# First norm of a layer in half tiles, and the first values product by halves of the contraction

**Profiler page.** How to read it: one execution, slowest core, us unless ns; L and a number is a source line. 1 busy time by engine, 2 the same in 40 slices (tenths; PEclk the granted TensorE clock), 3 DMA queues, 4 the chain that set the end, 5 groups by cost and what they waited for, 6 DMA issues and landing times.

```text
span 1139.3 us, 14341 instructions
## 1 busy us (share of the span) xinstructions
PE 1098.3 (96%) x5816; PEld 754.1 (66%) x5816; DVE 567.2 (50%) x896; ACT 464.3 (41%) x742; POOL 0.2 (0%) x4
## 2 busy tenths in 40 slices
PE   7999999999998999989999999999999899999897
PEld 6998888888874444333379988888888744343432
DVE  6669574557554232212277676745666532322222
ACT  5676566565542011000166846656555501000000
POOL 0000000000000000000000000000000000000000
PEclk9999999999999999999999999999999999999999
DMA  9545444253759999999954344453255799999994
GB/s 373 194 148 204 155 160 155 82 207 148 274 241 400 422 406 429 429 426 429 421 199 182 142 155 148 170 200 119 104 219 224 322 400 386 418 425 429 427 428 196
DMA packets 23954, 313.13 MB, mean 275 GB/s; under 512 B 3152, under 2 KB 3280, under 8 KB 5456
## 3 DMA queue, kind: packets, MB, share of 16 engines
q1 hardware_dynamic: 23616, 312.22, 68.3%
q10 hardware_dynamic: 272, 0.00, 0.0%
HBM read 311.16 MB, written 1.05 MB: 274 GB/s over the span
## 4 chain that ended last, share of the span: by engine, by line
PE 81%; DMA 13%; DVE 3%; ACT 2%; issue 1%; SPq 0%; DVEq 0%; ACTq 0%
PE slot L634 36%; PE M L962 12%; DMA ring_down<-in_w_down 9%; PE slot L993 9%; PE slot L615 8%; DMA ring_up<-in_w_up 3%; PE slot L858 3%; PE slot L922 2%; PE M L816 1%; PE M L794 1%; PE M L765 1%; PE slot L938 1%; PE M L805 1%; PE M L739 1%; PE M L938 1%
## 5 line engine op out<-in xcount | busy, mean ns | idle before, releaser
L1380 DVE TENSOR_TENSOR w_lo<-ring,w_hi 128x1024 fp32r<-128x1024 f32 x199 | 239.1, 1221 | 153.2 <-ACT w_hi L1042 151.6
L1042 ACT ACTIVATE w_hi<-ring 128x1024 fp32r<-128x1024 f32 x200 | 207.9, 1054 | 99.8 <-PE slot L634 74.3
L634 PE MATMUL slot<-w_hi,hT_hi 128*128 128x512 f32 x512 | 205.3, 401 | 0.5 <-DVE hT_lo L1397 0.5
L634 PE MATMUL slot<-w_lo,hT_hi 128*128 128x512 f32 x512 | 199.8, 390 | 0.0
L634 PE MATMUL slot<-w_hi,hT_lo 128*128 128x512 f32 x512 | 199.5, 390 | 0.0
L993 PE MATMUL slot<-ring_down,arena 128*64 128x512 f32 x512 | 123.2, 610 | 12.4 <-DMA ring_down<-in_w_down 9.1
L962 PE MATMUL M<-ring_up,arena 128*64 128x512 f32 x256 | 112.7, 593 | 3.1 <-DMA ring_up<-in_w_up 3.1
L1804 DVE TENSOR_TENSOR arena<-arena,M 128x512 f32<-128x512 f32 x16 | 11.0, 688 | 205.8 <-PE M L962 205.8
L962 PE MATMUL M<-ring,arena 128*64 128x512 f32 x384 | 111.6, 594 | 0.0
L634 PEld LDWEIGHTS slot<-w_hi,hT_hi 128*128 128x128 f32 x512 | 96.2, 188 | 21.2 <-DVE hT_lo L1397 1.3
L634 PEld LDWEIGHTS slot<-w_lo,hT_hi 128*128 128x128 f32 x512 | 96.1, 188 | 20.6
(11 more groups left out here) (265 smaller groups left out, 1589.5 us busy)
## 6 DMA issues: line engine op xcount, KB each, us to landing
ring<-in_w_mix SPq DMA_DIRECT2D x48, 2048.0 KB, 8.0
ring_down<-in_w_down SPq DMA_DIRECT2D x32, 2048.0 KB, 16.4
arena<-in_w_gate SPq DMA_DIRECT2D x16, 2048.0 KB, 20.0
ring<-in_w_gate SPq DMA_DIRECT2D x16, 2048.0 KB, 17.2
ring_up<-in_w_up SPq DMA_DIRECT2D x16, 2048.0 KB, 17.5
ring<-in_w_up SPq DMA_DIRECT2D x8, 2048.0 KB, 21.3
ring_odd<-in_w_up SPq DMA_DIRECT2D x8, 2048.0 KB, 25.9
ring<-in_w_mix SPq DMA_DIRECT2D x8, 512.0 KB, 8.5
```

The costliest lines, as they stand in the source:

```text
L634: last = mm(o[:, t * 512:(t + 1) * 512], h[:, 2 * n + cc, t * P:(t + 1) * P], w[:, cc * 512:(cc + 1) * 512], start=n == cc == k == 0, stop ...
L1042: A(piece_of(w_hi, i), source(i), ACT.Copy).then_inc(hi_ready.sem, 1)
L1380: v.tensor_tensor(piece_of(w_lo, i), source(i), piece_of(w_hi, i), ALU.subtract)\
```

**Old kernel.**

| | before |
|---|---|
| median of 3 runs | 1143.33 us (1143.23 to 1143.77) |
| profiled execution: time, span | 1141.09 us, 1139.3 us |
| busy in the span: PE, PEld, DVE, ACT | 1098.3, 754.1, 567.2, 464.3 us |
| chain that ended last | PE 81%, DMA 13%, DVE 3%, ACT 2%, issue 1% |
| heads of the two layers | 5.5 to 15.1 us, 568.6 to 577.8 us |

**Task.**

```python
def rmsnorm(x, gain):
    xf = x.astype(jnp.float32)
    y = xf * lax.rsqrt(jnp.mean(xf * xf, axis=-1, keepdims=True) + RMS_EPS)
    return (y * gain.astype(jnp.float32)).astype(x.dtype)

def reference(x, ...):
    for l in range(DEPTH):
        h = rmsnorm(x, norm1_gain[l])
        x = x + mixer_block(h, ...)      # proj = h @ w_in[l] (1024 x 8720), three branches, gates, output
        h = rmsnorm(x, norm2_gain[l])
        x = x + moe_ffn(h, ...)          # 16 experts, top 2
    return x
```

**Modification.** The norm, the transposes and both parts of `hT` are made by half tiles (512 columns, four row blocks). The first product runs over its weight pieces 0 and 1 for tile 0, then for tile 1, and then over pieces 2 and 3 for each tile; before, it ran piece by piece, each for both tiles. The order of the weight splits among the other work of ScalarE and VectorE changes, as do the dummy products of TensorE, and the first small load of constants is issued ahead of the first tile of x.

```diff
--- before.py
+++ after.py
@@ -308,11 +308,12 @@
         br_hi_ready, br_lo_ready = Signal("br_hi_ready", 3), Signal("br_lo_ready", 3)
         mgT_ps = Signal("mgT_ps", 2)
         mg_hi_ready, mg_lo_ready = Signal("mg_hi_ready", 2), Signal("mg_lo_ready", 2)
-        hT_hi_ready = Signal("hT_hi_ready", NT)
+        hT_hi_ready = Signal("hT_hi_ready", 2 * NT)
+        norm1_half, hT_lo_half = Signal("norm1_half", NT), Signal("hT_lo_half", NT)
         taken = [Signal(f"taken{i}", JOBS // 2, BASE) for i in range(2)]
         dve_step = Signal("dve_step", 85)
         rms_sq, rms_sd = Signal("rms_sq", 2 * NT), Signal("rms_sd", 2 * NT)
-        xn_ready, rinv_ready = Signal("xn_ready", NT), Signal("rinv_ready", NT)
+        xn_ready, rinv_ready = Signal("xn_ready", 2 * NT), Signal("rinv_ready", NT)
         tr_half, hT_half = Signal("tr_half", NT), Signal("hT_half", NT)
         rw_ready, parts_ps, parts_sb = Signal("rw_ready", 1), Signal("parts_ps", NT), Signal("parts_sb", NT)
         zero_one_ready, group_known = sem("zero_one_ready"), Signal("group_known", 1)
@@ -396,9 +397,8 @@
         @block.sync
         def _(sp):
             x_tiles = x.rearrange("b (t p) d -> p (b t) d", p=P)
-            sp.dma_start(xs[:, 0, :], x_tiles[:, 0, :]).then_inc(x_in[0], 16)
             sp.dma_start(cst[:, 0:NFIRST], const[:, 0:NFIRST]).then_inc(consts_in, 16)
-            for t in range(1, NT):
+            for t in range(NT):
                 sp.dma_start(xs[:, t, :], x_tiles[:, t, :]).then_inc(x_in[t], 16)
 
             start = 0
@@ -559,10 +559,32 @@
                 def norm1_transposes(t):
 
                     o = open_slot(J_NORM1 + t)
-                    pe.wait_ge(xn_ready.sem, xn_ready.at(l, t + 1))
-                    for cc in range(DC):
-                        last = nc.tensor.transpose(o[:, cc * P:(cc + 1) * P], xn[:, t, cc * P:(cc + 1) * P], ident)
-                    last.then_inc(job_done.sem, 1)
+                    for half in range(2):
+                        pe.wait_ge(xn_ready.sem, xn_ready.at(l, 2 * t + half + 1))
+                        for cc in range(4 * half, 4 * half + 4):
+                            last = nc.tensor.transpose(o[:, cc * P:(cc + 1) * P], xn[:, t, cc * P:(cc + 1) * P], ident)
+                        last.then_inc((norm1_half, job_done)[half].sem, 1)
+
+                def first_values():
+
+                    o = slotp[J_VA % 2]
+                    for half in range(2):
+                        for t in range(NT):
+                            if half == 0:
+                                pe.wait_ge(hT_lo_half.sem, hT_lo_half.at(l, t + 1))
+                                if t == 1:
+                                    taken_wait(J_NORM1)
+                            else:
+                                taken_wait(J_NORM1 + t)
+                            for n in range(2 * half, 2 * half + 2):
+                                pe.wait_ge(lo_ready.sem, lo_ready.at(l, n + 1))
+                                for cc in range(2):
+                                    for k, (w, h) in enumerate(((w_hi, hT_hi), (w_hi, hT_lo), (w_lo, hT_hi))):
+                                        last = mm(o[:, t * 512:(t + 1) * 512], h[:, 2 * n + cc, t * P:(t + 1) * P],
+                                                  w[:, n, cc * 512:(cc + 1) * 512], start=n == cc == k == 0,
+                                                  stop=n == PIECES - 1 and cc == 1 and k == 2)
+                                if t == NT - 1:
+                                    piece_done(n, last)
 
                 def norm2_transposes(t):
 
@@ -627,8 +649,6 @@
                         pe.wait_ge(lo_ready.sem, lo_ready.at(l, i + 1))
                         hi, lo = w_hi[:, i % PIECES, :], w_lo[:, i % PIECES, :]
                         for t in range(NT):
-                            if j == J_VA and n == 0:
-                                taken_wait(J_NORM1 + t)
                             for cc in range(2):
                                 for k, (w, h) in enumerate(((hi, h_hi), (hi, h_lo), (lo, h_hi))):
                                     last = mm(o[:, t * 512:(t + 1) * 512], h[:, 2 * n + cc, t * P:(t + 1) * P],
@@ -641,16 +661,18 @@
                 if l == 0:
                     keep_busy(6)
                     pe.wait_ge(x_in[0], 16)
-                    keep_busy(8)
+                    keep_busy(6)
+                else:
+                    keep_busy(3)
                 pe.wait_ge(rms_sd.sem, rms_sd.at(l, 1))
-                keep_busy(5)
+                keep_busy(3)
                 norm1_transposes(0)
                 pe.wait_ge(rms_sd.sem, rms_sd.at(l, NT))
-                keep_busy(3)
+                keep_busy(1)
                 norm1_transposes(1)
                 pe.wait_ge(hT_hi_ready.sem, hT_hi_ready.at(l, 1))
-                keep_busy(3)
-                time_major(J_VA)
+                keep_busy(2)
+                first_values()
 
                 pe.wait_ge(par_in, 16 * l + 16)
                 if l == 0:
@@ -1069,11 +1091,14 @@
                     else:
                         act.wait_ge(x_add[t], start + BASE)
                     norm_stats(0, t)
-                split_ahead(J_VA, 1 - PIECES)
                 for t in range(NT):
-                    act.wait_ge(job_done.sem, job_done.at(l, J_NORM1 + t + 1))
-                    A(hT_hi[:, :, t * P:(t + 1) * P], slotp[t][:, :].rearrange("p (c t) -> p c t", c=DC), ACT.Copy)\
-                        .then_inc(hT_hi_ready.sem, 1)
+                    for half in range(2):
+                        ready = (norm1_half, job_done)[half]
+                        act.wait_ge(ready.sem, ready.at(l, (t if half == 0 else J_NORM1 + t) + 1))
+                        A(hT_hi[:, 4 * half:4 * half + 4, t * P:(t + 1) * P],
+                          slotp[t][:, half * 512:(half + 1) * 512].rearrange("p (c t) -> p c t", c=4), ACT.Copy)\
+                            .then_inc(hT_hi_ready.sem, 1)
+                    split_ahead(J_VA, 1 - PIECES + t)
                 split_ahead(J_VA, 0)
                 act.wait_ge(par_in, 16 * l + 16)
                 act.wait_ge(lam_abs.sem, lam_abs.at(l, 1))
@@ -1383,19 +1408,31 @@
 
                 if l:
                     low_parts[0] = 1
-                for t in range(NT):
-                    inverse_rms(0, t)
-                    if t == 0:
-                        dve.wait_ge(gain1_in, 16 * l + 16)
-                    v.scalar_tensor_tensor(out=xn[:, t, :], in0=xs[:, t, :], scalar=rinv[:, t:t + 1], in1=gain_b,
-                                           op0=ALU.mult, op1=ALU.mult).then_inc(xn_ready.sem, 1)
-                if l == 0:
-                    split_ahead(J_VA, 1 - PIECES)
-                for t in range(NT):
-                    dve.wait_ge(hT_hi_ready.sem, hT_hi_ready.at(l, t + 1))
-                    s = slice(t * P, (t + 1) * P)
-                    v.tensor_tensor(hT_lo[:, :, s], slotp[t][:, :].rearrange("p (c t) -> p c t", c=DC), hT_hi[:, :, s],
-                                    ALU.subtract).then_inc(taken[t].sem, 1)
+                def normed(t, half):
+                    cols = slice(half * 512, (half + 1) * 512)
+                    v.scalar_tensor_tensor(out=xn[:, t, cols], in0=xs[:, t, cols], scalar=rinv[:, t:t + 1],
+                                           in1=gain_b[:, cols], op0=ALU.mult, op1=ALU.mult).then_inc(xn_ready.sem, 1)
+
+                def first_hT_low(t, half):
+                    dve.wait_ge(hT_hi_ready.sem, hT_hi_ready.at(l, 2 * t + half + 1))
+                    part = hT_hi[:, 4 * half:4 * half + 4, t * P:(t + 1) * P]
+                    v.tensor_tensor(hT_lo[:, 4 * half:4 * half + 4, t * P:(t + 1) * P],
+                                    slotp[t][:, half * 512:(half + 1) * 512].rearrange("p (c t) -> p c t", c=4), part,
+                                    ALU.subtract).then_inc((hT_lo_half.sem, taken[t].sem)[half], 1)
+
+                inverse_rms(0, 0)
+                dve.wait_ge(gain1_in, 16 * l + 16)
+                normed(0, 0)
+                normed(0, 1)
+                inverse_rms(0, 1)
+                normed(1, 0)
+                first_hT_low(0, 0)
+                normed(1, 1)
+                split_ahead(J_VA, 1 - PIECES)
+                first_hT_low(0, 1)
+                first_hT_low(1, 0)
+                split_ahead(J_VA, 2 - PIECES)
+                first_hT_low(1, 1)
                 split_ahead(J_VA, 2 - PIECES)
                 dve.wait_ge(par_in, 16 * l + 16)
                 v.memset(xpad[:, :, 0:TAPS - 1], 0.0).then_inc(pad_ready.sem, 1)
```

**Effect.** New time over old: 0.9978, so close to no change.

The changed kernel takes 1140.47 us (median of 9 timings, 1139.40 to 1141.76) against 1143.33 us (9 timings, 1141.09 to 1144.34): a ratio of 0.9978, 95% interval 0.9968 to 0.9988. That is 2.5 us less, somewhere between 1.4 and 3.7.

What follows compares the result with a forecast made beforehand. TensorE was taken to bound the kernel, with only its own 48 matmuls running during the first values product. Gains of 0 us in layer 0 and 0.2 us in layer 1 gave 1143.1 us, range 1141.9 to 1144.3.

Steps and rivals of the forecast that it cites:

- The transposes start near 10.3 us, since there are four dummies fewer.: Head of layer 0: with 15 dummies instead of 19, tile 0's transposes start near 10.3 us instead of 11.62.
- What the earlier start wins in layer 0 a new wait for weight piece 1 gives back.: Layer 0, first product: starts 1.0 us earlier, waits about 1.1 us after six matmuls, ends near 26.2 us; gain 0.
- Layer 1 gains 0.2 us.: Head of layer 1: two dummies instead of three, and halves, start the product near 577.6 instead of 577.81 us; gain 0.2 us.
- 1143.33 us is the base, and the traced execution stands for it.: Whole kernel: gains summed from the profiled execution's rows, 0 + 0.2 us, were taken to make 1143.1 us.
- The rival, a fall of the granted clock from fewer dummies and a wait in the product,: Each layer's product: TensorE's clock halves for some 4 us, time about 1147 us; chance of slower by over 0.2%: 0.06.
- TensorE's clock to be full from the start: Heads of the layers: granted clock taken as 1.00, three dummies as 0.83 us.

**Why the prediction was wrong.**

The forecast was 1143.1 us, no measurable change; measured were 1140.47 us, 0.22% less (0.12% to 0.32%). The main cause is the step it left out: the first small load of constants, issued ahead of the first tile of x. With that move alone in the kernel before, the time fell from 1143.24 to 1140.28 us (ratio 0.9974, interval 0.9963 to 0.9985), the whole gain of the change. With only these two loads put back in their old order, the changed kernel took 1142.30 us, a ratio to the kernel before of 0.9993 (0.9983 to 1.0003), so no gain is shown without that move. The forecast put this term at nothing without a word.

- **"The transposes start near 10.3 us, since there are four dummies fewer."** They started at 9.10 us. (With three dummies at 0.83 us, four fewer make it 10.5 us rather than 10.3.) The forecast moved the dummies' number and not their start, though the dummies of before began at 5.55 us, on the arrival of those constants. With the constants first they begin at 3.00 us, and VectorE's sine sums, in whose wake the norm starts, end 2.0 us earlier. The norm then waits for the load of its gain until 7.87 us, and the transposes still stand behind the last dummy. With the new dummy counts alone in the kernel before they began at 11.12 us, and the time fell by 1.8 us (0.8 to 3.0); with both moves and whole tiles it was 1140.53 us, no less than with the constants alone, so the two gains overlap and do not add up.
- **"What the earlier start wins in layer 0 a new wait for weight piece 1 gives back."** The mechanism was right and smaller: start at 13.17 us instead of the forecast 14.15, the low part of piece 1 at 15.35 us instead of 16.6, so 2.18 us between them instead of 2.45, and about 0.8 us lost (0.61 us idle and the tail of the matmul before) instead of 1.1. It cost 0.8 us of the 1.95 us by which the product started earlier, and 1.16 us stayed. Left out was that the whole chain starts earlier with the constants. With x first in the changed kernel, the order that the forecast in effect reckoned with, the product started at 15.88 us and was over at 27.86 us, not at 26.2 us. The forecast took the dummies at full pace from the start, and in that execution they ran at half pace for 5.7 us.
- **The half tiles.** The forecast did not price them apart from the dummies. In layer 0 they cost: with constants and dummies as in the changed kernel but whole tiles and the old order of the product, the product was over at 24.12 us, against 25.16 us with them. The time of the two kernels was the same (1140.53 and 1140.47 us); in the two traces layer 1 went the other way, 21.29 against 19.91 us, with part of the former at half clock.
- **"Layer 1 gains 0.2 us."** The way was right and the size too small: it gained 0.49 us in the stretch from the experts' last combine to the end of the product. Traces of kernels with whole tiles and no fall of the clock there have 20.40 to 20.43 us, the two with half tiles 19.91 and 19.95 us. The product started at 577.42 instead of the forecast 577.6 us, though the stretch had begun 0.11 us later.
- **"1143.33 us is the base, and the traced execution stands for it."** The trace that the sums were read from took 1141.09 us, 2.2 us under the median. In two further executions of the same kernel the product of layer 0 was over at 26.82 and 27.13 us instead of 26.32, and in one of them layer 1's stretch took 21.98 instead of 20.40 us. Over three executions of before against the one of after, this gives 26.76 - 25.16 = 1.6 us in layer 0 and 20.94 - 19.91 = 1.0 us in layer 1, together 2.6 us, an estimate beside the measured 2.5 us. That the two are so near is in part luck: one fall of the clock in three executions is 0.5 us of it, and the stretches behind the routers are left out.
- **The rival, a fall of the granted clock from fewer dummies and a wait in the product,** did not show in the head of either layer of the changed kernel. It did show in layer 1 in both kernels that had the new dummy counts with whole tiles (21.29 and 21.58 us), and once in three executions of before. That the half tiles guard against it fits two traces without a fall and two with one; it is not shown.

The forecast held TensorE's clock to be full from the start, as the column of the profile has it. By the pace of the dummies (6 or 7 instructions in a microsecond, later 10 to 12) TensorE ran at 1.2 GHz for its first 2.9 to 5.7 us. The Trainium skill, "TensorE: Matmul & The Clock Gate", Part 1, has TensorE start at half rate and rise under sustained work at a moment that differs from run to run; the traces agree. It puts that spread at ±500 ns, where the eight traces here span 2.8 us, and the measurement decides.

What stays open: whether the change makes falls of the clock rarer or more frequent over many executions, and how much of the 2.5 us is of that kind. A fall behind the router of layer 0 cost 1.3 to 1.4 us in three of eight traces: the changed kernel's, that of the kernel before with the constants first, and one of three of the kernel before. Why the clock falls in one execution and not in another is not shown.

**What to carry to other kernels.**

Read the first loads as part of the change: which engine's first instruction waits for which load, and what is issued ahead of it. Here 72.5 KB, on which the dummies of TensorE and the sums of VectorE hung, were worth all that the change gained when they went ahead of 512 KB. Work that only keeps an engine busy is on the path too, once real work stands behind a fixed number of it: the new numbers of dummies alone, four fewer ahead of the first transposes, took 1.8 us (0.8 to 3.0) off the time.

When halves shorten a chain, look at what they bring forward. Here the second weight piece was due after six matmuls instead of twelve, while the engines that make it had more small work in front of it.

Before a difference of a few microseconds is summed from one trace, compare that execution's time with the median. If they differ by as much as the sought effect, take the marks from two or three executions.

**What the runs showed of the hardware.**

With the constants issued first they were in use at 3.00 us, with 512 KB ahead of them at 5.36 to 5.70 us. The work on the x tile behind them was not later for it: ScalarE began with it at 5.05 to 5.27 us, when the tile had landed, and at 5.45 to 5.79 us when the tile was issued first, since ScalarE then waited for the constants. Also not expected: the gain, issued at 2.29 us in either order of the changed and unchanged kernels, let the norm start at 7.86 to 7.94 us in three traces with the constants first, and at 8.43 to 9.79 us in five with x first. Part of the latter is VectorE's own sine sums, but in two of them (9.67 and 9.79 us) the wait was for the load. In none of the five did it reach the transposes, which stood behind the dummies.

TensorE's dummies came to their full pace 2.9 to 5.7 us after the first of them, at another moment in each execution. PEclk in the profile read 1.00 before that too, where they ran at half their later pace. There, counting like instructions tells more than the column.
